# Attention score steps of sixteen matmuls over four banks instead of eight over two, in a fused encoder layer

## The diff under test

AS goes from 4 to 8, so that an `as` step has up to eight block positions (sixteen matmuls, four banks) and 128 queries with five key blocks take three steps (16, 16 and 8 matmuls) in place of five of 8. Over the eight tiles that makes 84 steps of 140, with the same 1120 matmuls and 280 exponentials. With a step's four banks counted as its uses, the bank assignment is worked out anew. Four pairs of neighbours in the heavy order HEAD swap places, and SHIFT is replaced by another table, which moves light steps of all kinds.

```diff
@@ HEAD, four of its lines
-    "gm0.0.0 gm0.0.1 gm0.0.2 gm0.0.3 aq.1.0 mv.1.0 aq.1.1 mv.1.1 aq.1.2 mv.1.2 aq.1.3 mv.1.3 "
-    "ak.1.0 av.1.0 ak.1.1 av.1.1 av.1.2 ak.1.2 ak.1.3 av.1.3 wb0.0.0 az.1.0 wb0.0.1 az.1.1 "
-    "wb0.0.2 az.1.2 ga1.0.0 wb0.0.3 az.1.3 gm1.0.0 gm1.0.1 ga1.0.1 gm1.0.2 ga1.0.2 gm1.0.3 ga1.0.3 "
-    "wb1.0.0 wb1.0.1 mo.1.0 mo.1.1 wb1.0.2 mo.1.2 wb1.0.3 mo.1.3 mz.1.0 ga0.1.0 mz.1.1 ga0.1.1 "
+    "gm0.0.0 gm0.0.1 gm0.0.2 gm0.0.3 aq.1.0 mv.1.0 aq.1.1 mv.1.1 aq.1.2 mv.1.2 mv.1.3 aq.1.3 "
+    "ak.1.0 av.1.0 ak.1.1 av.1.1 av.1.2 ak.1.2 ak.1.3 av.1.3 wb0.0.0 wb0.0.1 az.1.0 az.1.1 "
+    "wb0.0.2 az.1.2 ga1.0.0 wb0.0.3 gm1.0.0 az.1.3 gm1.0.1 ga1.0.1 gm1.0.2 ga1.0.2 gm1.0.3 ga1.0.3 "
+    "wb1.0.0 wb1.0.1 mo.1.0 mo.1.1 wb1.0.2 mo.1.2 mo.1.3 wb1.0.3 mz.1.0 ga0.1.0 mz.1.1 ga0.1.1 "
...
-AS = 4
+AS = 8
...
@@ SHIFT, the first of about 250 entries that change, come or go
 SHIFT = {
-    ("ac", "S"): -1.4,
-    ("ac", "S", 1, 0): 1.6,
+    ("ac", "S"): -1.0,
+    ("ac", "S", 1, 0): 1.5,
...
-    ("am", "m", 1): -1.6,
-    ("am", "m", 3, 0): -1.6,
-    ("am", "m", 3, 1): -0.1,
...
+    ("am", "m"): -0.1,
+    ("am", "m", 0, 1): 1,
+    ("am", "m", 2, 1): -1,
...
-    ("as", "m", 0, 1): 0.2,
-    ("as", "m", 0, 2): -2.5,
-    ("as", "m", 0, 3): 2.5,
-    ("as", "m", 1, 3): 2.5,
-    ("as", "m", 2): 1,
-    ("as", "m", 2, 0): 1.6,
-    ("as", "m", 3): -1.6,
...
+    ("as", "m", 0): 1.4,
+    ("as", "m", 0, 0): 0.1,
+    ("as", "m", 0, 2): 0.2,
+    ("as", "m", 1): 2.5,
+    ("as", "m", 1, 0): -0.2,
+    ("as", "m", 2): 0.4,
+    ("as", "m", 3): -0.2,
+    ("as", "m", 3, 1): 0.1,
```

More of the change, by code:

```diff
@@ L269 @@
     ("al", "S", 0, 1): 1,
-    ("al", "S", 1, 0): -1,
-    ("am", "m", 1): -1.6,
-    ("am", "m", 3, 0): -1.6,
-    ("am", "m", 3, 1): -0.1,
[L274 to L278, removed]
+    ("al", "S", 1, 0): -1.6,
+    ("am", "m"): -0.1,
+    ("am", "m", 0, 1): 1,
+    ("am", "m", 2, 1): -1,
+    ("am", "m", 3, 0): -0.1,
+    ("am", "m", 3, 1): -0.6,
+    ("am", 0, 0): 0.4,
+    ("am", 1, 0): -2.5,
+    ("am", 1, 1, 1): -1,
@@ L279 @@
+    ("am", 1, 2): -0.6,
+    ("am", 1, 3, 0): 0.2,
     ("an", "S"): 0.6,
     ("an", "S", 0): 0.2,
[L281 to L284, removed]
-    ("an", 0, 2, 0): -0.2,
[L286 to L301, removed]
-    ("aps", "S", 1, 1): -1,
-    ("as", "m", 0, 1): 0.2,
-    ("as", "m", 0, 2): -2.5,
-    ("as", "m", 0, 3): 2.5,
-    ("as", "m", 1, 3): 2.5,
-    ("as", "m", 2): 1,
-    ("as", "m", 2, 0): 1.6,
-    ("as", "m", 3): -1.6,
[L310 to L334, removed]
@@ L335 @@
-    ("as", 7, 1, 2): -1,
-    ("as", 7, 2): -2.5,
-    ("as", 7, 2, 1): -1,
+    ("an", "m"): 0.8,
+    ("an", "m", 0, 0): -1.5,
+    ("an", "m", 0, 1): -0.1,
+    ("an", "m", 2): -1.6,
+    ("an", "m", 3): -2.5,
+    ("an", 0, 2, 0): -0.2,
+    ("an", 0, 3, 1): 0.4,
+    ("an", 1): -1.2,
+    ("an", 1, 0, 1): -0.4,
+    ("an", 1, 1, 0): -1.6,
+    ("an", 1, 1, 1): -0.4,
+    ("an", 1, 3): -0.1,
+    ("ap", "m", 0): 0.2,
+    ("ap", "m", 0, 0): -3.1,
+    ("ap", "m", 0, 1): 0.2,
+    ("ap", "m", 1): 0.4,
@@ new lines @@
+    ("ap", "m", 1, 0): 0.2,
+    ("ap", 0, 0, 1): 0.2,
+    ("ap", 0, 1): 0.2,
+    ("ap", 0, 2): -0.2,
+    ("ap", 0, 2, 1): -0.2,
+    ("ap", 0, 3, 1): 0.2,
+    ("ap", 1, 0): -0.4,
+    ("ap", 1, 1): -0.4,
+    ("ap", 1, 1, 0): 0.1,
+    ("ap", 1, 2, 0): 0.2,
+    ("ap", 1, 2, 1): -0.6,
+    ("ap", 1, 3, 0): 0.4,
+    ("ap", 1, 3, 1): 1.6,
+    ("aps", "S", 1, 1): -1,
+    ("as", "m", 0): 1.4,
[3 more added lines that the diff above has]
+    ("as", "m", 1, 0): -0.2,
@@ L338 @@
+    ("as", "m", 2): 0.4,
+    ("as", "m", 3): -0.2,
+    ("as", "m", 3, 1): 0.1,
+    ("as", 0, 1): 0.1,
+    ("as", 0, 1, 0): 0.6,
+    ("as", 0, 2, 0): -0.1,
+    ("as", 0, 3): 1.6,
+    ("as", 1): 0.4,
+    ("as", 1, 0): -0.2,
+    ("as", 1, 0, 1): 1.6,
+    ("as", 1, 1, 0): 1,
+    ("as", 1, 1, 1): -1.4,
+    ("as", 1, 2): -1,
     ("ass", "S"): -1.0,
@@ L341 @@
     ("at", "S", 0): 3.5,
[L342 to L345, removed]
+    ("at", "S", 1): 2.1,
+    ("at", "m", 2): 1.6,
+    ("at", 0): -0.1,
+    ("at", 0, 3): 0.6,
+    ("at", 1, 0): -2.5,
+    ("co", "S"): -0.4,
     ("el", 0): 2.05,
@@ L348 @@
     ("ft", "S", "ak", 3): -1.45,
+    ("ft", "S", "aq"): -0.2,
     ("ft", "S", "aq", 3): -1.5,
-    ("ft", "m", "aq"): -0.1,
+    ("ft", "S", "mk"): -0.6,
+    ("ft", "m", "aq", 2): 1.6,
     ("ft", "m", "mq"): -0.65,
+    ("ft", "m", "mq", 0): 1,
+    ("ft", "m", "mq", 2): 0.6,
     ("ft", 0): 0.4,
     ("ft", 0, "ak", 1): 0.6,
+    ("ft", 0, "ak", 3): 0.2,
     ("ft", 0, "mk"): -0.4,
@@ L356 @@
     ("ft", 0, "mk", 2): 1,
-    ("ft", 1): -0.65,
+    ("ft", 0, "mk", 3): 0.1,
+    ("ft", 1): -0.45,
     ("ft", 1, "ak"): 1.05,
+    ("ft", 1, "ak", 3): 0.4,
     ("ft", 1, "aq"): 0.6,
@@ L365 @@
     ("ft", 1, "mq"): 0.4,
+    ("ft", 1, "mq", 0): 0.1,
     ("ft", 1, "mq", 2): 1.05,
[L367 to L370, removed]
     ("fu", "S", "aq"): 2.5,
[L372 to L375, removed]
+    ("fu", "S", "aq", 3): -0.2,
+    ("fu", "S", "mk"): 0.8,
+    ("fu", "m", "ak"): -0.1,
+    ("fu", "m", "ak", 1): -0.4,
+    ("fu", "m", "ak", 2): 0.4,
+    ("fu", "m", "aq", 0): -0.1,
+    ("fu", "m", "mk"): 0.4,
     ("fu", "m", "mq"): -0.6,
+    ("fu", "m", "mq", 0): 0.3,
     ("fu", 0, "ak", 0): -1.6,
@@ L379 @@
     ("fu", 0, "aq", 0): -0.6,
-    ("fu", 0, "mk"): 0.2,
+    ("fu", 0, "mk"): 0.4,
     ("fu", 0, "mq", 0): -0.2,
@@ L383 @@
     ("fu", 1): -0.2,
+    ("fu", 1, "ak"): -0.1,
+    ("fu", 1, "ak", 0): 0.2,
+    ("fu", 1, "aq", 3): -1,
     ("fu", 1, "mk"): 1,
@@ L388 @@
     ("fu", 7): 0.2,
-    ("fu", 7, "ak", 1): 0.2,
-    ("fu", 7, "aq"): 0.4,
     ("fu", 7, "mq"): -0.25,
@@ L393 @@
     ("fv", "S", "ak"): 0.9,
-    ("fv", "S", "ak", 0): -0.4,
+    ("fv", "S", "ak", 0): -0.8,
     ("fv", "S", "ak", 1): 1.6,
     ("fv", "S", "ak", 2): -1,
+    ("fv", "S", "aq"): -0.1,
+    ("fv", "S", "aq", 2): -1.6,
     ("fv", "S", "aq", 3): -1,
[L398 to L404, removed]
+    ("fv", "S", "az"): 0.2,
+    ("fv", "S", "az", 3): 0.8,
+    ("fv", "m"): -0.1,
+    ("fv", "m", "ak", 0): -0.4,
+    ("fv", "m", "aq"): 2.45,
+    ("fv", "m", "aq", 0): -1,
+    ("fv", "m", "az"): 0.6,
+    ("fv", "m", "mz"): 0.4,
+    ("fv", "m", "mz", 0): -0.2,
+    ("fv", 0, "ak", 1): 1,
     ("fv", 0, "ak", 2): 1,
     ("fv", 0, "aq"): -0.6,
+    ("fv", 0, "aq", 1): 0.1,
     ("fv", 0, "az"): 0.4,
+    ("fv", 0, "az", 0): 0.6,
     ("fv", 0, "az", 1): -0.1,
@@ L410 @@
     ("fv", 0, "mz"): -0.2,
+    ("fv", 0, "mz", 2): -0.2,
     ("fv", 0, "mz", 3): 1,
     ("fv", 1): 0.55,
+    ("fv", 1, "ak", 0): -0.1,
     ("fv", 1, "ak", 2): 1,
@@ L416 @@
     ("fv", 1, "aq", 2): 2.0,
+    ("fv", 1, "aq", 3): 0.1,
     ("fv", 1, "az"): -1,
     ("fv", 1, "mz"): 0.6,
-    ("fv", 7, "aq"): 0.05,
-    ("fv", 7, "az"): 2.5,
-    ("fv", 7, "az", 1): -0.4,
+    ("fv", 1, "mz", 2): -0.2,
+    ("fv", 1, "mz", 3): 0.1,
+    ("fv", 7, "aq"): 1.65,
     ("gc", "m", 0): 7.95,
     ("gc", 0): 3.45,
-    ("gc", 7): 0.2,
     ("gt", 1): -0.6,
-    ("ko", "m"): -2.5,
-    ("ko", 7): 0.6,
+    ("ko", "S"): 0.6,
+    ("ko", "S", 0): 1.6,
+    ("ko", "m", 0): 0.4,
     ("ma", "S"): 0.4,
     ("ma", "S", 1): 0.6,
-    ("ma", "m", 1): 0.6,
+    ("ma", "m"): -0.8,
+    ("ma", "m", 1): 2.1,
+    ("ma", "m", 3): 0.6,
     ("ma", 0): 0.2,
-    ("ma", 0, 0): -0.4,
+    ("ma", 0, 0): 1.2,
     ("ma", 0, 3): 0.2,
-    ("ma", 7): 1.6,
+    ("ma", 1): -0.4,
     ("mb", "S"): -0.4,
     ("mb", "m"): -0.1,
+    ("mb", "m", 1): 0.6,
     ("mb", 0, 0): 0.4,
     ("mb", 0, 1): -0.6,
-    ("mb", 0, 3): -0.4,
+    ("mb", 0, 3): -0.5,
     ("mb", 1): -1.05,
+    ("mb", 1, 0): -1.6,
     ("mb", 1, 2): 0.1,
-    ("mb", 7): 0.6,
+    ("mb", 1, 3): 2.5,
     ("mc", "S"): 0.1,
-    ("mc", "S", 1): -0.2,
+    ("mc", "S", 1): 0.2,
+    ("mc", "m"): 1.4,
     ("mc", "m", 2): 1.25,
     ("mc", 0): 1.15,
+    ("mc", 0, 2): -0.4,
     ("mc", 0, 3): -0.4,
+    ("mc", 1): 0.1,
     ("mc", 1, 2): 3.25,
-    ("mc", 7): 1,
-    ("md", "m"): -1,
+    ("md", "m"): 0.2,
+    ("md", 0, 3): 0.2,
     ("md", 1, 0): 0.4,
     ("md", 1, 2): 1.6,
-    ("md", 7): 1,
+    ("mf", "S"): 0.2,
     ("mf", "S", 0): 0.3,
@@ L456 @@
     ("mf", "m"): 0.4,
-    ("mf", "m", 0): -0.6,
-    ("mf", 0, 2): 0.6,
+    ("mf", "m", 0): 0.1,
+    ("mf", "m", 2): 0.6,
+    ("mf", 0, 1): 0.6,
+    ("mf", 0, 2): 0.7,
     ("mf", 1, 2): 0.6,
-    ("mf", 7): -0.6,
-    ("mf", 7, 0): 0.1,
     ("mg", "S"): 0.4,
     ("mg", "S", 1): 1,
+    ("mg", "m"): 0.4,
     ("mg", 0, 0): -0.6,
@@ L466 @@
     ("mg", 0, 3): 1.6,
+    ("mg", 1, 0): -0.2,
     ("mh", "S", 1): 0.1,
-    ("mh", "m"): -0.1,
-    ("mh", "m", 0): 1,
+    ("mh", "m"): -1,
+    ("mh", "m", 0): 0.2,
+    ("mh", "m", 1): 0.1,
+    ("mh", "m", 3): -0.1,
+    ("mh", 0): -0.6,
     ("mh", 0, 1): -1,
@@ L472 @@
     ("mh", 1, 1): -2.25,
-    ("mh", 7): -0.2,
+    ("mh", 1, 2): -1.6,
     ("mh", 7, 2): -1.05,
     ("mn", "S", 1): 0.2,
+    ("mn", "m", 2): 0.6,
     ("mn", 0, 1): 1.05,
```

(42 more changed lines are left out.)

## What the kernel has to compute

```python
for l in range(DEPTH):                                   # DEPTH = 1
    mq, mk, mv, mo, mz, mi, mf, aq, ak, av, az, gm, ga = in_projection(xp, norm_g[l], w_in[l], b_in[l])
    h_m, ... = mlstm_branch(mq, mk, mv, mo, mi, mf, ...)  # conv, SiLU, chunkwise matrix memory
    q, k, v = attn_heads(aq, ak, av, q_norm_g[l], k_norm_g[l])
    h_a = band_attention_prompt(q, k, v, rel_bias[l])
    xp = merge_out(xp, h_m, mz, h_a, az, gm, ga, w_bm[l], w_ba[l], w_out[l])

def attend(q, k, v, dist, valid, rel_bias):              # own chunk of 64 and the 8 before it
    bias = rel_bias[:, jnp.clip(dist, -REL_CLIP, REL_CLIP) + REL_CLIP].astype(jnp.float32)
    s = jnp.einsum("bqhd,bkhd->bhqk", q, k, preferred_element_type=jnp.float32) * (A_HEAD_DIM ** -0.5) + bias
    if valid is not None:
        s = jnp.where(valid, s, -jnp.inf)
    p = jax.nn.softmax(s, axis=-1)                       # 8 heads of 64
    return jnp.einsum("bhqk,bkhd->bqhd", p.astype(v.dtype), v)
```

## The kernel as it stood

| | |
|---|---|
| time, three runs (us) | 1235.32 median, 1233.44 to 1236.38 |
| the profiled execution's own time (us) | 1233.1 |
| its span on the slowest core (us) | 1231.6 |
| spans of the eight cores (us) | 1226.6 to 1231.6 |
| mean granted clock of the cores | 0.989 to 0.995 |
| PE busy | 1180.6 us, 96% of the span |
| VectorE busy | 865.1 us, 70% |
| ScalarE busy | 753.1 us, 61% |
| GpSimd busy | 327.1 us, 27% |
| DMA | 222.91 MB, mean 181 GB/s |
| chain that ended last, by engine | PE 75%, DVE 13%, issue 6%, ACT 3% |

### Its profile

One profiled execution on the slowest core, in us unless ns is written; L12 is line 12 of the kernel. 1 busy time (PEld: TensorE's weight loads), 2 busy tenths in 40 slices (PEclk: granted clock), 3 DMA queues, 4 the chain that ended last, 5 costly groups with the idle time before them and its releaser, 6 DMA issues.

```text
span 1231.6 us, 29206 instructions; the slowest of 8 cores (1226.6 to 1231.6 us)
## 1 busy us (share of the span) xinstructions
PE 1180.6 (96%) x8674; PEld 599.5 (49%) x8674; DVE 865.1 (70%) x1687; ACT 753.1 (61%) x1561; POOL 327.1 (27%) x556
## 2 busy tenths in 40 slices
PE   4789999999999999999999999999999999999998
PEld 2344555454444554445544454445544455445553
DVE  4778878546885679836897478846797468875535
ACT  4766866646666576566665475666656667667430
POOL 4224432443211322123221222123221222131313
PEclk9988999999999999999999999999999999999999
DMA  9996996997756557574645656465654646466473
GB/s 189 199 227 141 212 192 156 195 268 187 223 164 182 161 154 217 159 227 140 196 155 172 205 146 212 132 191 156 187 174 150 181 130 212 148 217 197 138 233 117
DMA packets 117639, 222.91 MB, mean 181 GB/s; under 512 B 13984, under 2 KB 15792, under 8 KB 117232
## 3 DMA queue, kind: packets, MB, share of 16 engines
q1 hardware_dynamic: 102000, 192.98, 51.1%
q0 software_dynamic: 14736, 26.80, 14.1%
q10 hardware_dynamic: 752, 1.27, 0.4%
HBM read 205.47 MB, written 40.17 MB: 199 GB/s over the span
## 4 chain that ended last, share of the span: by engine, by line
PE 75%; DVE 13%; issue 6%; ACT 3%; DMA 1%; DVEq 1%; POOL 0%; POOLq 0%; SPq 0%; ACTq 0%
PE ps_B L1060 40%; PE ps_B L1236 9%; PE ps_B L1070 8%; PE ps_B L1248 6%; DVE sb_CA L1611 5%; PE ps_B L1161 3%; PE ps_B L1177 2%; DVE sb_qkT L1621 2%; PE ps_B L1043 1%; PE ps_B L1081 1%; DMA sb_scr<-x_p 1%; PE ps_B L1119 1%; DVEq L746 1%; PE ps_B L1224 1%; DVE sb_ybuf L1834 1%
## 5 line engine op out<-in xcount | busy, mean ns | idle before, releaser
L1060 PE MATMUL ps_B<-sb_hT,sb_ring 128*128 128x512 bf16 x2816 | 662.8, 383 | 2.7 <-DVE sb_hT L1522 1.5
L1060 PEld LDWEIGHTS ps_B<-sb_hT,sb_ring 128*128 128x128 bf16 x2816 | 265.0, 99 | 303.2 <-issue 16.4
L1454 ACT ACTIVATE sb_PT<-ps_B 128x512 bf16<-128x512 f32 x280 | 149.4, 601 | 63.5 <-PE ps_B L1161 59.0
L1611 DVE SCALAR_TENSOR_TENSOR sb_CA<-sb_zr,sb_cpack,sb_CA 128x512 f32<-128x512 bf16 x192 | 149.8, 780 | 21.6 <-POOL sb_zr L1882 6.3
L1970 POOL TENSOR_TENSOR sb_mixT<-sb_scr 128x512 bf16<-128x512 f32 x60 | 77.6, 1293 | 228.2 <-DVE sb_scr L1827 199.0
L1394 ACT ACTIVATE sb_thg<-ps_B,sb_bfm_h 128x512 bf16<-128x512 f32 x120 | 82.5, 694 | 67.0 <-PE ps_B L1060 64.2
L1070 PE MATMUL ps_B<-sb_ring,sb_hT 128*128 128x512 bf16 x512 | 121.6, 381 | 1.2 <-DVE sb_hT L1522 1.1
L1248 PE MATMUL ps_B<-sb_ring,sb_mixT 128*128 128x512 bf16 x512 | 120.0, 379 | 1.9 <-POOL sb_mixT L1970 0.9
L1827 DVE SCALAR_TENSOR_TENSOR sb_scr<-sb_thg,ps_B 128x512 f32<-128x512 bf16 x116 | 76.4, 683 | 37.0 <-PE ps_B L1236 33.9
L1936 POOL TENSOR_TENSOR sb_rho<-sb_wcol,sb_mhalf 128x4 f32<-128x4 f32 (+1 forms) x34 | 41.4, 1217 | 208.4 <-DVE sb_wcol L1746 189.0
L1361 ACT ACTIVATE sb_qsq<-ps_B,sb_cpack 128x512 bf16<-128x512 f32 x64 | 43.8, 685 | 62.6 <-PE ps_B L1060 62.4
(11 more groups left out here) (262 smaller groups left out, 1747.0 us busy)
## 6 DMA issues: line engine op xcount, KB each, us to landing
sb_ring<-wscr SPq DMA_DIRECT2D x460, 256.0 KB, 3.8
sb_ring<-w_all POOLq DMA_DIRECT2D x84, 256.0 KB, 10.5
wscr<-sb_ring SPq DMA_DIRECT2D x68, 256.0 KB, 7.7
sb_xin<-x_p SPq DMA_DIRECT2D x30, 512.0 KB, 5.0
sb_ybuf<-x_p SPq DMA_DIRECT2D x56, 256.0 KB, 4.0
y_p<-sb_ybuf SPq DMA_DIRECT2D x56, 256.0 KB, 2.9
v_p<-sb_stage SPq DMA_DIRECT2D x8, 256.0 KB, 2.9
k_p<-sb_KTr POOLq DMA_DIRECT2D x2, 1024.0 KB, 5.9
```

The source lines that it names most:

```text
L1060: i = pe.matmul(tokens(bank(s)[:, 0:NT], t), lhsT=wv[:, kc, :], rhs=hT_of(t, kc), start=(kc == 0), stop=(kc == 7))
L1454: act.activation(out=PT[:, o:o + 512], in_=bank(s, n)[:, :], func=AF.Exp, scale=0.125) \
L1611: dve.scalar_tensor_tensor(out=acc, in0=zr[z][:, jt:jt + 512], scalar=cw[:, ch * 4 + jt:ch * 4 + jt + 1], in1=acc, op0=ALU.mult, op1=ALU.a ...
```

## On the chip

Run time went up by 1.1%.

| | before | after |
|---|---|---|
| time, median (us) | 1235.85 (1233.44 to 1236.52, 4 runs) | 1248.97 (1248.86 to 1249.02, 4 runs) |
| ratio to before, 95% interval | | 1.0113 (1.0101 to 1.0124) |
| span of the slowest core (us) | 1231.6 | 1247.4 |
| spans of the eight cores (us) | 1226.6 to 1231.6 | 1237.1 to 1247.4 |
| places of score steps in TensorE's order | 112 | 84 |

The change costs 1.1%, 13 us. The forecast was 1231.4 us, in a range of 1225.5 to 1237.5. Some sets of runs further down hold one or more executions in which the cores of one die ran at a lower clock: the medians given are over all executions of a set, the ratios over the others alone.

A forecast was written before the change was run, and what follows sets the result against it. The prediction took TensorE to bound the kernel where the change acts. From 1235.3 us it took 5.4 us for fewer score places and added 1.5 us for PSUM, giving 1231.4 us, 8 times in 10 between 1225.5 and 1237.5.

The forecast's parts named there:

- TensorE bounds the kernel, and its stream moves the end one for one: From 133 to 1200 us TensorE is busy 1053.9 of 1067 us, so its stream moves the end nearly one for one.
- A place of score steps removed saves 0.18 us: In TensorE's stream, sixteen score matmuls cost 0.82 us in two places, 0.64 in one: 0.18 us saved per place removed.
- Thirty places fewer: Score steps' places in TensorE's order fall from about 110 to 80, at 0.18 us each: a saving of 5.4 us.
- PSUM takes 1.5 us: Four banks filled at once, emptied by ScalarE at 601 ns each, cost TensorE about 1.5 us; half the steps find others free.
- Only the score steps were priced: The forecast's terms were entries into score matmuls (5.4 us saved) and PSUM (1.5 us lost); moved light steps had no term.
- The way to the other side: Four exponentials delay projections' evictions; 56 sixteen-matmul steps stall TensorE 0.2 us each, 11 us, near 1241 us; slower by over 0.2%: 0.17.

## Looking back

### Why the prediction was wrong

The main cause, as measured: the whole loss of 13 us comes from the two ends of each core's work, where the new order puts steps too close behind the data that they wait for and, in smaller part, fills four of eight PSUM banks at once. With the change in tiles 2 to 6 alone the kernel took 1233.17 us, 0.9991 of before (0.9970 to 1.0012); with the change in tiles 0, 1 and 7 and the running streams alone it took 1247.74 us, 1.0115 of before (1.0097 to 1.0133), which is all of the loss of the whole change (1.0113). In that second kernel TensorE's waits grew by about 10 us for data and by about 4 us for a PSUM bank, sorted by whether the instruction that released TensorE wrote what the step reads.

- **TensorE bounds the kernel, and its stream moves the end one for one.** Held. In the changed kernel the last output projection starts 12.4 us later than before, as a mean of the cores, and the time is 13 us longer.
- **A place of score steps removed saves 0.18 us.** Held: about 0.21 us. The Trainium skill, TensorEngine Tiling (Array Packing), section Key Properties, says that changing the tiling mode drains TensorE; the trace agrees so far that a step on 64 rows between steps on 128 adds 0.44 us with eight matmuls and only 0.22 us more with sixteen.
- **Thirty places fewer give back 5.4 us.** Held, by the same reckoning: 28 fewer (112 to 84), about 6 us. Waits took more than this gain.
- **PSUM takes 1.5 us, as half the steps stand where other banks are free.** This step failed. It took the banks to be free by the average load of ScalarE (664 of 1067 us), when what counts is who holds a bank at that place. TensorE's waits for a bank grew from 7.8 to 26.3 us. Even in the middle, where the change does no harm, they grew from 2.0 to 9.8 us; that is more than the 6 us that all removed places give back, and the middle still came out 2.1 us ahead, so these waits do not add up to a loss one for one. With the exponentials cut to half their columns from tile 2 on, 10.5 us stood between the two kernels (1244.44 and 1233.96 us) in place of 13.1, so only some 3 to 4 us of the 13 hang on the length of the four exponentials, with an uncertainty of about 3 us. By who released TensorE, only about 3 of the waits' microseconds were ended by an exponential of scores; the rest were ended by steps of VectorE or by activations of other chains. The Trainium skill, TensorEngine Tiling (Array Packing), section PSUM Bottleneck, says that tiling speeds up TensorE but not the emptying of PSUM; the trace agrees in that the exponential of a bank took 607 ns against 601, however many banks a step filled.
- **Only the score steps were priced.** This step failed too, and it was the larger omission. The diff moves light steps of every kind, and the forecast gave those moves no term. Waits for data grew by 8.8 us, and a kernel with steps of eight and only the places of the steps outside attention new took 1256.48 us, 22 us over before. Three waits can be named, which took 2.6, 2.2 and 2.2 us where the kernel before waited 0.3 us and twice not at all. The matmul that sums the squares of tile 1's last K chunk moved behind a branch projection, so that only one projection in place of two stands between it and the first scores, and these wait 2.6 us for that K chunk. Between the V projections of tiles 1 and 2, at 340 us, a product with V waits 2.2 us for the masked exponentials; the group of four such waits, 4.2 us, is the largest of TensorE's waits in the changed kernel from 133 to 1215 us. And the entry that had put the input transposes of tile 7 one heavy step earlier is gone, so its first projection waits 2.2 us. The first and the third stand (2.65 and 2.35 us) in the kernel with steps of eight just named: these two are of the places, not of the width.
- **The way to the other side, each of 56 wide steps stalling TensorE by 0.2 us, 1241 us.** The direction was right, the picture was not: 54 of the 84 new steps are in tiles 2 to 6 and cost nothing in sum, while the 30 others stand in the part that costs the 13 us. How much of that is their width and how much the places around them was not tried apart.

The two halves of the change are not additive. Wide steps with the attention's new places but all others old took 1270.75 us, 36 us over before; the other places new with steps of eight took 1256.48 us, 22 us over; together they lose 13. Given the other new places, the wide steps with their own places are thus a gain of 7 to 9 us (by the ratios 1.0172 and 1.0113, and by the distances to before of 21.8 and 13.1 us). Open is which of the moved entries at the ends make up the rest beyond the waits that are named; no single entry was put back by itself, and the four swaps in HEAD and the entries of the running streams were not tried apart.

The rows of the first named wait. The changed kernel on its slowest core (scores L1199):

```profile
228.15 0.38 PE L1119 MATMUL ps_B<-sb_qsq,sb_blk 128*128 128x512 bf16 x1
228.36 1.89 PE L1098 MATMUL ps_B<-sb_hT,sb_ring 128*128 128x512 bf16 x8
232.81 1.04 PE L1199 MATMUL ps_B<-sb_aqT,sb_KTr 64*128 64x128 bf16 x16 [2.56 <-DVE sb_KTr L1731]
```

The kernel before, core 1, where a branch projection (L1236) stands between as well:

```profile
222.51 0.38 PE L1081 MATMUL ps_B<-sb_qsq,sb_blk 128*128 128x512 bf16 x1
222.72 1.89 PE L1060 MATMUL ps_B<-sb_hT,sb_ring 128*128 128x512 bf16 x8
224.45 1.03 PE L1236 MATMUL ps_B<-sb_hmT,sb_ring 128*128 128x512 bf16 x4
225.31 1.03 PE L1236 MATMUL ps_B<-sb_haT,sb_ring 128*128 128x512 bf16 x4
...
226.83 0.40 PE L1161 MATMUL ps_B<-sb_aqT,sb_KTr 64*128 64x128 bf16 x8 [0.30 <-DVE sb_KTr L1693]
```

The second, first in the waits view of the changed kernel and then in its timeline (the product with V is L1215; the view gives the total, the times and the longest), and the same product in the kernel before, core 1 (L1177):

```profile
PE ps_B L1215 <- DVE sb_PT L1821: 4.2, 4, 2.2
```

```profile
340.49 0.77 PE L1215 MATMUL ps_B<-sb_Vr,sb_PT 128*128 128x65 bf16 x20 [2.20 <-DVE sb_PT L1821]
```

```profile
329.26 0.77 PE L1177 MATMUL ps_B<-sb_Vr,sb_PT 128*128 128x65 bf16 x20
329.87 7.07 PE L1060 MATMUL ps_B<-sb_hT,sb_ring 128*128 128x512 bf16 x32
```

The third, the entry into tile 7. The kernel before, core 1 (transposes L1043, output projection L1248), and then the changed kernel (transposes L1081, projection L1098), with what VectorE did before the copy L1560:

```profile
1011.18 0.61 PE L1043 MATMUL ps_B<-sb_identb,sb_xs 128*128 128x128 bf16 x8
1011.63 1.89 PE L1248 MATMUL ps_B<-sb_ring,sb_mixT 128*128 128x512 bf16 x8
1013.45 0.40 PE L1161 MATMUL ps_B<-sb_aqT,sb_KTr 64*128 64x128 bf16 x8
1013.78 1.90 PE L1060 MATMUL ps_B<-sb_hT,sb_ring 128*128 128x512 bf16 x8
```

```profile
1021.22 0.61 PE L1081 MATMUL ps_B<-sb_identb,sb_xs 128*128 128x128 bf16 x8
1021.63 0.42 DVE L1812 TENSOR_TENSOR sb_hmT<-ps_B,sb_GMT 128x512 bf16<-128x512 bf16 x1
1021.97 0.68 DVE L1872 SCALAR_TENSOR_TENSOR sb_ybuf<-ps_B,sb_ybuf 128x512 f32<-128x512 f32 x1
1022.57 1.21 DVE L1560 TENSOR_TENSOR sb_hT<-ps_B,sb_cpack 128x1024 bf16<-128x1024 bf16 x1
...
1024.03 0.98 PE L1098 MATMUL ps_B<-sb_hT,sb_ring 128*128 128x512 bf16 x3 [2.20 <-DVE sb_hT L1560]
```

The transposes end at 1021.8 us (1021.22 and 0.61 us long), but VectorE is then in a gating product and next does an output addition, which stand ahead in its order; the copy that the projection waits for begins at 1022.57 and takes 1.21 us.

### What to carry to other kernels

When a change rewrites an order, price every move and not only the one in its title: lay the steps of both traces side by side and look where the lateness grows. Tiles of a pipeline's fill and drain have neighbours of their own, so an order that suits the repeated tiles may fail there; try the change in the middle alone. A merged step saves its switches but takes its buffers in one piece, and whether they are free is a question of who holds them at that place, not of the mean load of the engine that empties them. Waits that grow are not yet a loss: look at whether the lateness grows with them.

### What the runs showed of the hardware

A stall of TensorE can cost more than its length. Behind the 2.20 us wait at the entry of tile 7, the granted clock fell from 1.00 to 0.59 of full, that is for most of the stretch to its lower level, 1.2 GHz, and eight matmuls took 3.12 us that take 1.90 us at full clock. The windows view of the changed kernel, core 0 (the columns are the stretch, its length, the busy time of PE, PEld, DVE, ACT and POOL, the granted clock, the DMA share and GB/s):

```profile
1015.00:1021.50 6.50, 6.45 (x54) 3.51 (x50) 3.99 (x8) 5.04 (x10) 2.04 (x5) 1.00 0.44 139
1021.50:1024.00 2.50, 0.34 (x6) 0.16 (x3) 2.50 (x5) 0.00 (x0) 0.00 (x0) 1.00 0.20 73
1024.00:1027.10 3.10, 3.07 (x9) 1.24 (x10) 0.45 (x2) 0.00 (x0) 0.00 (x0) 0.59 0.40 115
1027.10:1030.00 2.90, 2.74 (x18) 1.13 (x17) 0.49 (x1) 1.75 (x4) 0.00 (x0) 0.85 0.26 90
1030.00:1034.00 4.00, 4.00 (x37) 2.12 (x37) 3.13 (x5) 3.20 (x7) 3.03 (x5) 1.00 0.65 194
```

It does not fall behind every such stall, nor on every core alike: core 4 waited 2.29 us at the same step, and its granted clock stayed at 1.00. Counting half of the time that the clock stood at its lower level between 133 and 1215 us, the mean core lost 2.1 us before and 4.5 us after. The core without one such fall there is the fastest of the changed kernel, at 1237.1 us, and the slowest, at 1247.4 us, has four; but the core with six took 1246.5 us. In the kernel that waited most for banks (30.7 us; steps of sixteen with the attention's places new and all others old, 1270.75 us) the clock fell three to ten times on each core, and the mean core lost 12.4 us so. As the slowest core is what counts, a stall that all cores share is paid again by those on which the clock falls. The Trainium skill, TensorE: Matmul & The Clock Gate, section A second HAM failure mode: psum-queue depth-cycling, tells of a kernel that cycles through PSUM banks and idles between its groups of matmuls so often that the clock swings between its two levels, which costs it throughput; the three to ten falls of the clock in the kernel with the most bank waits agree with it, while the windows above show a single fall behind a wait for data.
